# Roots from sums of squared features, last attention turns written out, and taps moved behind the key runs

## The diff under test

The sum of squares of the core's own columns and sample is no longer taken from token tiles. VectorE squares the feature tiles as they arrive, and TensorE adds them over the partitions with a matrix of ones (1/D), between the products of the first unit; ScalarE takes the roots from that sum, and TensorE turns them to the other layout with three one-column products. The early token tiles are not loaded; a fourth tile joins the halo's. There are 20 warm-up products and no longer 10. Taps ahead of the key runs go from 63 to 52, between the first runs from four times 3 to three times 3, and in the turns from 2 to 3 each. The last turns are written out in an order of their own, with small filling products, two weighings split in parts, a second buffer for the turned shares of the last head pair, and two negations of weight units moved from GpSimd to VectorE. Packing of keys signals each half.

```diff
-WARM = 10
+WARM, FILL = 20, 4
...
-GROUP_AT = {12 + 5 * g: g for g in range(GROUPS)}
+GROUP_AT = {12 + 4 * g: g for g in range(GROUPS)}
-TAPS_U, TAPS_RUN = 5, 63
-RUN_TAPS, TURN_TAPS = 3, 2
+TAPS_U, TAPS_RUN = 5, 52
+RUN_TAPS, TURN_TAPS = 3, 3
...
-            sp.dma_start(xt_s[0:DEC, :], x_t[0:DEC, 6, :]).then_inc(xt_in[3], 16)
-            for i in range(3):
-                sp.dma_start(xt_own[:, i, :], x_t[:, 3 + i, :]).then_inc(xt_in[i], 16)
...
+            sp.dma_start(xt_mid[:, :], x_t[:, 3, :]).then_inc(xt_in[1], 16)
...
+            def first_unit():
+                def sums(i):
+                    pe.wait_ge(x_squared, i + 1)
+                    for k in (2 * i, 2 * i + 1):
+                        last = pe.matmul(bank(7)[:, 0:NU], ones_d[:, :], x_sq[:, k, :], start=k == 0, stop=k == KD - 1)
+                    return last
...
+                    pe.matmul(out, wh, a_hi[:, k, C_U:NT], start=k == 0, stop=False)
+                    pe.matmul(out, wh, a_lo[:, k, C_U:NT], start=False, stop=False)
+                    if k % 2:
+                        last = sums(k // 2)
+                last.then_inc(summed, 1)
...
+            def turn_roots():
+                pe.wait_ge(rstd_ready, 1)
+                for t in range(4, VT):
+                    n = P if t < VT - 1 else DEC
+                    last = pe.matmul(bank(6)[0:n, t - 4:t - 3], rstd[0:1, t * P:t * P + n], ident[0:1, 0:1],
+                                     start=True, stop=True)
...
-                    pe.wait_ge(rcol_ready, 2)
-                    spread_roots(3, VT).then_inc(spread, 1)
+                    turn_roots()
...
-                    spread_roots(0, 3).then_inc(spread, 1)
+                    spread_roots(0, 4).then_inc(spread, 1)
...
+            pe.wait_ge(out_lo, 2)
+            fill(FILL)
+            score(12)
+            score(13)
+            turn(11)
+            fill(FILL)
+            score(14)
+            turn(12)
+            weigh(2, (1, 2, 3))
+            score(SAMPLE_TURN)
+            turn(13)
+            weigh(2, (4, 0, 5))
+            score(16)
+            turn(14)
...
+            turn(SAMPLE_TURN)
+            turn(16)
+            weigh_sample()
+            weigh(3, (1, 2, 3))
             turn_sample()
-            weigh(FT - 1)
+            weigh(3, (4, 0, 5))
...
-            root(3, 6, P)
-            root(6, 7, DEC)
+            act.activation(rstd[:, C_U:NT], bank(7)[:, 0:NU], ACT.Ln, bias=RMS_EPS).then_inc(rstd_log, 1)
+            act.wait_ge(rstd_log, 1)
+            act.activation(rstd[:, C_U:NT], rstd[:, C_U:NT], ACT.Exp, scale=-0.5).then_inc(rstd_ready, 1)
...
+            def square(i):
+                tiles = xu[:, 2 * i:2 * i + 2, :]
+                dve.wait_ge(xu_in[i], 16)
+                dve.tensor_tensor(x_sq[:, 2 * i:2 * i + 2, :], tiles, tiles, ALU.mult).then_inc(x_squared, 1)
...
-            for r in range(AHEAD):
+            for r in range(AHEAD - 1):
                 evacuate(r)
                 if r:
                     pack_low(r - 1)
-                if r < AHEAD - 1:
+                if r < AHEAD - 2:
                     taps(tapped, min(tapped + RUN_TAPS, DVE_TAPS))
                     tapped = min(tapped + RUN_TAPS, DVE_TAPS)
+            pack_low(AHEAD - 2)
+            evacuate(AHEAD - 1)
             shift(0)
...
+            shift(12)
+            shift(13)
+            normalize(12)
+            negate(W_OUT + 3)
+            shift(14)
+            normalize(13)
+            ln_centre(2)
+            ln_centre(3)
+            shift(SAMPLE_TURN)
+            normalize(14)
+            take_low(2)
+            negate(W_OUT + 4)
+            shift(16)
+            normalize(SAMPLE_TURN)
+            normalize(16)
```

More of the change, by code:

```diff
@@ L193, in build @@
         sx = place(at, "sx", [P, P])
+        pT_last = place(at, "pT_last", [P, 2, 6, OWN])
         at = region("o_room", *[[P, FT, W]] * 4)
@@ L215, in build @@
         kp = place(at, "kp", [P, 2, 2, HALO + OWN], F32R)
-        xt_own = place([start], "xt_own", [P, 3, D])
+        x_sq = place([start], "x_sq", [P, KD, NU])
         products = place([start], "products", [P, FT, OWN_S, TAPS])
@@ L222, in build @@
         start = at[0]
+        xt_mid = place([start], "xt_mid", [P, D])
         q_hi = place(at, "q_hi", [P, 2, 2, OWN], F32R)
@@ L266, in turn_before, with turned_shares @@
             return max((i for i in range(t) if BUF[i] == BUF[t]), default=None)
+        def turned_shares(n):
+            return pT_last if n == FT - 1 else pT
         def bias(h):
@@ L294, in build @@
         xh_in = [sem(f"xh_in{i}") for i in range(4)]
-        xt_in = [sem(f"xt_in{i}") for i in range(5)]
+        xt_in = [sem(f"xt_in{i}") for i in range(2)]
         cache_in = [sem(f"cache_in{i}") for i in range(3)]
@@ L405, in load_halo @@
                 sp.dma_start(xh[:, 2 * i:2 * i + 2, :], x_h[:, 2 * i:2 * i + 2, :]).then_inc(xh_in[i], 16)
-            loads(4, 6)
+            load(4)
             load_halo(0)
+            load(5)
+            load_halo(1)
             load(6)
-            load_halo(1)
             load_halo(2)
@@ L551, in _ @@
             pe.wait_ge(setup, 3)
-            for j in range(2 * FT):
-                def split_ready(k):
+            def first_unit():
+                out = bank(0)[:, 0:NU]
+                def sums(i):
[3 more added lines that the diff above has]
+                    return last
+                for k in range(KD):
                     if k == 0:
@@ L559, in split_ready @@
                     pe.wait_ge(au_lo, k + 1)
-                if j == 7:
+                    wh = w_hi[:, 0, k * P:(k + 1) * P]
+                    pe.matmul(out, wh, a_hi[:, k, C_U:NT], start=k == 0, stop=False)
[3 more added lines that the diff above has]
+                last.then_inc(summed, 1)
+                lo_wait(0)
+                for k in range(KD):
+                    last = pe.matmul(out, w_lo[:, 0, k * P:(k + 1) * P], a_hi[:, k, C_U:NT], start=False,
+                                     stop=k == KD - 1)
+                last.then_inc(unit_done, 1)
+            def turn_roots():
[4 more added lines that the diff above has]
+                                     start=True, stop=True)
+                last.then_inc(turned_root, 1)
+            first_unit()
+            for j in range(1, 2 * FT):
+                if j == 6:
+                    pe.wait_ge(rcol_ready, 1)
+                elif j == 7:
                     pe.wait_ge(rstd_ready, 1)
                 project(W_U + j, bank(j)[:, 0:NU], lambda k: a_hi[:, k, C_U:NT], lambda k: a_lo[:, k, C_U:NT],
-                        range(KD), ready=split_ready if j == 0 else None).then_inc(unit_done, 1)
+                        range(KD)).then_inc(unit_done, 1)
                 if j == 2:
-                    pe.wait_ge(rcol_ready, 2)
-                    spread_roots(3, VT).then_inc(spread, 1)
+                    turn_roots()
             for s in range(4):
@@ L667, in turn, with weigh @@
                 last.then_inc(turned, 1)
[L669 to L675, removed]
+            def weigh(n, parts=(1, 2, 3, 4, 0, 5)):
+                if parts[0] == 1:
+                    pe.wait_ge(t_copied, TURN_OF[4 * n + 3] + 1)
+                    if n:
+                        pe.wait_ge(out_lo, n)
+                for j in parts:
                     q0, q1 = {0: (0, P), 5: (P, OWN)}.get(j, (0, OWN))
@@ L678, in weigh @@
                         c = (2 * n + e) * HD
-                        last = pe.matmul(o_psum[half(e), q0:q1], v[:, j, c:c + HD], pT[:, e, j, q0:q1],
-                                         start=j == 1, stop=j == 5)
-                last.then_inc(pv_done, 1)
+                        last = pe.matmul(o_psum[half(e), q0:q1], v[:, j, c:c + HD],
+                                         turned_shares(n)[:, e, j, q0:q1], start=j == 1, stop=j == 5)
+                if parts[-1] == 5:
+                    last.then_inc(pv_done, 1)
             def weigh_sample():
@@ L733, in _ @@
             score(0)
-            for t in range(NTURN):
+            for t in range(THREE):
                 if t + AHEAD < RUNS:
@@ L741, in _, with fill @@
                     column_mean(bank(7)[:, 0:W], ones_c, ssum[:, 0:W]).then_inc(ln_mean, 1)
[L742 to L746, removed]
+                score(t + 1)
                 if t and pv_pair(t - 1) is not None:
                     weigh(pv_pair(t - 1))
-                if t == NTURN - 1:
-                    weigh_sample()
                 turn(t)
[L753 to L758, removed]
+            def fill(n):
+                for i in range(n):
+                    pe.matmul(bank(6)[:, 0:P], ones_d[:, :], ident[:, :], start=True, stop=True)
+            pe.wait_ge(out_lo, 2)
[12 more added lines that the diff above has]
+            turn(14)
+            for k in range(FT):
+                pe.wait_ge(ln_squared, k + 1)
```

(130 more changed lines are left out.)

49 lines of the change are left out of this document (20 added, 29 removed).

## What the kernel has to compute

```python
def rmsnorm(x, g):
    y = xf * lax.rsqrt(jnp.mean(xf * xf, axis=-1, keepdims=True) + RMS_EPS)
    return (y * g.astype(jnp.float32)).astype(x.dtype)
...
def conformer_conv(u_glu, conv_past, w_dw, b_dw, ln_g, ln_b):
    a, g = jnp.split(u_glu, 2, axis=-1)
    u = a * jax.nn.sigmoid(g)
    buf = jnp.concatenate([conv_past.astype(u.dtype), u], axis=1)
    y = lax.conv_general_dilated(buf, w_dw[:, None, :].astype(u.dtype), (1,), 'VALID', ...) + b_dw   # 31 taps
    y = jax.nn.silu(layernorm(y, ln_g, ln_b))
...
def trunk_layer(x, kv_past, conv_past, g_mix, w_in, ...):
    z = rmsnorm(x, g_mix) @ w_in
    q, k, v, u = jnp.split(z, [ATTN_WIDTH, 2 * ATTN_WIDTH, 3 * ATTN_WIDTH], axis=-1)
    ...
    x = x + jnp.concatenate([o_attn, o_conv], axis=-1) @ w_out
    h = rmsnorm(x, g_ffn)
    x = x + (jax.nn.silu(h @ w_gate) * (h @ w_up)) @ w_down
```

## The kernel as it stood

| | us |
|---|---|
| time, median of 3 | 408.14 |
| time of the profiled execution | 408.82 |
| span of the profiled core, the slowest | 407.0 |
| spans of the 8 cores | 401.3 to 407.0 |
| TensorE (PE) busy | 379.7 (93%) |
| VectorE (DVE) busy | 248.2 (61%) |
| ScalarE (ACT) busy | 222.6 (55%) |
| GpSimd (POOL) busy | 112.5 (28%) |

### Profiler output for the unedited kernel

One profiled execution on the slowest core, in us unless ns is written; L12 is line 12 of the kernel. 1 busy time (PEld: TensorE's weight loads), 2 busy tenths in 40 slices (PEclk: granted clock), 3 DMA queues, 4 the chain that ended last, 5 costly groups with the idle time before them and its releaser, 6 DMA issues.

```text
span 407.0 us, 7147 instructions; the slowest of 8 cores (401.3 to 407.0 us)
## 1 busy us (share of the span) xinstructions
PE 379.7 (93%) x2872; PEld 360.1 (88%) x2872; DVE 248.2 (61%) x472; ACT 222.6 (55%) x380; POOL 112.5 (28%) x77
## 2 busy tenths in 40 slices
PE   5799999997999996979998999999999999999992
PEld 4799877796999995659998999999999999999991
DVE  0839898999686758433775986445443554553532
ACT  3676477755566756362765555455454546454431
POOL 1000021120220113400004553444345424444422
PEclk9599999999799999889999999999999999999998
DMA  7999999674888699600946556555555565566612
GB/s 205 327 310 283 274 142 143 174 162 112 192 203 231 153 300 300 112 2 3 278 134 206 181 183 184 180 194 174 199 166 196 166 201 200 186 194 201 206 50 105
DMA packets 22984, 75.43 MB, mean 185 GB/s; under 512 B 3556, under 2 KB 4196, under 8 KB 22824
## 3 DMA queue, kind: packets, MB, share of 16 engines
q1 hardware_dynamic: 18056, 58.45, 45.9%
q0 software_dynamic: 4320, 15.73, 18.2%
q10 hardware_dynamic: 576, 0.80, 0.7%
HBM read 72.77 MB, written 2.45 MB: 185 GB/s over the span
## 4 chain that ended last, share of the span: by engine, by line
PE 68%; DMA 13%; DVE 9%; ACT 4%; issue 4%; POOL 1%; POOLq 0%; ACTq 0%; DVEq 0%
PE s_psum L534 9%; PE s_psum L529 9%; PE s_psum L530 9%; PE a_psum L530 6%; PE a_psum L529 6%; DMA w_hi<-w_units 6%; PE a_psum L534 6%; DVE y L1171 4%; DMA comb<-band_bias 3%; DMA w_raw<-w_units 3%; PE r_psum L529 3%; PE r_psum L530 3%; PE r_psum L534 3%; DVE y L1193 2%; PE o_psum L530 2%
## 5 line engine op out<-in xcount | busy, mean ns | idle before, releaser
L470 POOL TENSOR_TENSOR w_lo<-w_raw,w_hi 128x1024 fp32r<-128x1024 f32 x32 | 80.3, 2509 | 142.6 <-ACT w_hi L839 142.6
L839 ACT ACTIVATE w_hi<-w_raw 128x1024 fp32r<-128x1024 f32 x80 | 84.4, 1056 | 26.6 <-DMA w_raw<-w_units 26.3
L1124 DVE TENSOR_TENSOR w_lo<-w_raw,w_hi 128x1024 fp32r<-128x1024 f32 x49 | 61.1, 1249 | 36.4 <-ACT w_hi L839 30.8
L529 PE MATMUL s_psum<-f_hi,w_hi 128*128 128x260 f32 x168 | 41.6, 284 | 0.8 <-ACT w_hi L839 0.8
L530 PE MATMUL s_psum<-f_lo,w_hi 128*128 128x260 f32 x168 | 41.3, 283 | 0.0
L1171 DVE SCALAR_TENSOR_TENSOR y<-u,cst,y 128x256 f32<-128x256 f32 x80 | 33.6, 480 | 0.7
L529 PEld LDWEIGHTS s_psum<-f_hi,w_hi 128*128 128x128 f32 x168 | 31.5, 188 | 1.0 <-issue 1.0
L492 POOL DMA_DIRECT2D w_lo<-w_units x15 | 13.8, 917 | 66.0 <-ACT w_lo L844 65.4
L530 PEld LDWEIGHTS s_psum<-f_lo,w_hi 128*128 128x128 f32 x168 | 31.7, 189 | 0.0
L481 POOL DMA_DIRECT2D w_hi<-w_units x15 | 10.7, 714 | 67.9 <-PE a_psum L534 58.8
L1090 ACT ACTIVATE p_hi<-tmp 128x260 fp32r<-128x260 f32 x22 | 9.3, 422 | 35.7 <-DVE tmp L1426 35.7
(11 more groups left out here) (312 smaller groups left out, 1080.5 us busy)
## 6 DMA issues: line engine op xcount, KB each, us to landing
w_raw<-w_units SPq DMA_DIRECT2D x80, 512.0 KB, 3.7
w_hi<-w_units POOLq DMA_DIRECT2D x15, 512.0 KB, 8.6
w_lo<-w_units POOLq DMA_DIRECT2D x15, 512.0 KB, 7.7
comb<-band_bias SPq DMA_DIRECT2D x8, 640.0 KB, 10.1
xh<-x_h SPq DMA_DIRECT2D x4, 482.0 KB, 7.9
xt_own<-x_t SPq DMA_DIRECT2D x3, 512.0 KB, 12.7
xt_halo<-x_t SPq DMA_DIRECT2D x1, 1536.0 KB, 11.1
xu<-x_u SPq DMA_DIRECT2D x4, 318.0 KB, 7.6
```

Of the source, the lines that this page charges most:

```text
L470: pool.tensor_tensor(w_lo[:, n % SLOTS, :], w_raw[:, n % SLOTS, :], w_hi[:, n % SLOTS, :].bitcast(F32), ALU.subtract).then_inc(lo_done["po ...
L529: pe.matmul(out, wh, hi(k), start=start and k == kts[0], stop=False)
L839: act.activation(w_hi[:, n % SLOTS, :], w_raw[:, n % SLOTS, :], ACT.Copy).then_inc(hi_done, 1)
L1124: dve.tensor_tensor(w_lo[:, n % SLOTS, :], w_raw[:, n % SLOTS, :], w_hi[:, n % SLOTS, :].bitcast(F32), ALU.subtract).then_inc(lo_done["dve ...
```

## Expected

TensorE, busy 93% of the span, was taken to set the time. From 408.1 us: +2.5 opening sums, -5.5 earlier keys, +0.5 extra taps, -4 final turns, about 401.5 us; range 396.5 to 407.0 us.

## Measured

The kernel now needs 1.0% less time.

The kernel after takes 404.34 us (median of 4 runs, 403.97 to 406.22) against 408.79 us for the kernel before in the same session: a ratio of 0.990 with a 95% interval of 0.987 to 0.993. It is 4.45 us faster (about 4.1 us by the ratio); 6.6 us were forecast, and the time lies in the range given. Executions of 423 to 434 us, in which some cores show a lower granted clock than the others throughout, are left out of every time given here (two of the kernel before, four of one of the experiments).

The account below looks back on a forecast made before the run.

Parts of the forecast that it names:

- The start: First unit: eight column sums, 4.3 us at full clock, partly paid by ten more warm-up products; 2.5 us lost.
- The taps: Ahead of the key runs: 14 fewer taps bring VectorE 5.8 us earlier, ending TensorE's wait; 5.5 us gained.
- The extra tap in the turns: Eight turns: one more tap each, 3.3 us of VectorE, mostly under TensorE's key runs; 0.5 us lost.
- The last turns: From head 6's bias landing to the last weighing's end: written-out order cuts 23.2 to about 19 us; 4 us gained.

Follow-up runs that it names:

- the start alone: Kernel before with only squared features summed by TensorE, 20 warm-ups, no early token tiles, fourth tile beside the halo's: 411.31 and 412.80 us.

## Afterwards

### Why the forecast came out as it did

The forecast was 401.5 us, a gain of 6.6 us from 408.1 us (its terms add up to 401.6 us); the kernel took 404.3 us, a gain of 4.45 us from 408.8 us beside it. The main cause of the gain is the written-out order of the last attention turns: put alone into the kernel before, it made it 5.8 us faster (402.0 us, ratio 0.986, interval 0.980 to 0.992). Which part of it does this, the order, the split weighings, the small filling products or the negations moved to VectorE, was not separated. The other parts did not help by themselves: the start alone made it slower (411.3 and 412.8 us), and the taps' places alone changed nothing measurable (408.35 us).

- **The start: near in size by luck, wrong in mechanism.** The forecast gave 2.5 us lost, because eight column sums on TensorE would cost 4.3 us at the full clock and a longer warm-up would pay for part. The sums did measure 1.07 us a pair, 4.3 us in all, but the first unit ended at 18.6 us and not at 18.4 us: TensorE was waiting for features there, and the sums filled the gaps. With 10 warm-ups and not 20 it ended at 18.9 us, at no cost in time, though seven cores then stood at 0.50 to 0.67 from 9 to 12 us. The step that failed is pricing added work in full on an engine that was not full: from 9 to 15 us of the kernel before it was busy with products 3.1 to 3.4 of 6 us on the three cores read. The start alone does cost 3.0 us at turn 11 and about 3.9 us in time, elsewhere: the third weight unit that is cast in flight takes 16.2 us to land and not 12.0 us (medians) beside busier transfers, ScalarE comes to the tap products behind it 3.0 us later, and VectorE and the first score come late with them. What makes the transfers slower was not separated.
- **The taps: direction right, two terms taken from one core.** 5.5 us were to come from a wait of 3.9 us for VectorE's keys and 1.5 us at the low clock behind it. Both are the slowest core's. At the median of eight the wait is 2.7 us. The clock behind it was low on five cores, and from the first score to turn 1 four of these took 0.5 us more than the three at the full clock, the slowest 1.2 us more. With the taps' places alone changed, 1.6 us of the wait stayed on every core, the first score came 1.3 us earlier and turn 11 0.6 us, and the time gained nothing measurable (ratio 0.998, 0.995 to 1.002). With the start's change and the last turns it looks different: turn 11 is at 159.8 us with the start alone and at 155.7 us in the whole change, 4.1 us apart. But the whole change also packs the fourth keys ahead of the fifth evacuation, and signals each half of a packing. How much of the 4.1 us is the taps and how much is that was not tried.
- **The extra tap in the turns: right.** 0.5 us were given; with the taps alone the stretch from turn 1 to turn 11 grew from 46.1 to 46.7 us.
- **What was left out: a transfer takes the place of the wait.** ScalarE negates two weight units in the first turns. TensorE now came to turn 1 3.0 us earlier, but the second of the units landed at 113.4 us and not at 112.2 us (medians), and ScalarE stood up to 1.8 us for the first and 2.0 to 3.1 us for the second. Negating one turn later brought turn 4 from 124.5 to 122.7 us.
- **The last turns: right in kind, too small, and then cut.** 23.2 us on the slowest core, from the landing of head 6's bias to the end of the last weighing, were to become 19 us, with some 16 us of TensorE's work in them. From turn 11 to that end, where cores can be compared, it was 22.7 us before at the median. It becomes 16.7 to 17.3 us wherever the bias is there in time, 5.4 to 6 us less; one such core has TensorE busy 15.9 of 16.7 us at the full clock, the slowest core before 17.7 of 23.2 us at a mean of 0.85. On four cores of the whole change it took 18.4 to 21.2 us, and on these the shift of the turn that needs the bias had waited 1.7 to 3.0 us for it. The forecast had said that this wait would stay. It was 0.4 us on the core that it read, and what it missed is that it grows as the turns get quicker, because the transfer stands behind 2 MB of cache. Issued ahead of the cache, it landed after 5.9 us and not 14.3 us (slowest cores), no core waited, and the kernel took 401.95 us, 1.4 to 2.4 us less, by which run it is set against.

The sum, from the parts measured alone: start +3.9 us, taps -0.65 us (by the ratio, and within noise), last turns -5.8 us give -2.6 us. The whole change gained 4.45 us, about 2 us more. The further 3.5 us at turn 11 that taps and packing bring when the start's change is there would make it -6 us, and the late bias takes 1.4 to 2.4 us of that. The start's share rests on two runs, so this is an account and not a proof: it closes to about a microsecond.

### What to carry to other kernels

Price a wait, and a stretch at the low clock, from all cores, not from the slowest one of one trace, and before counting on it look for the next transfer that the work will run into: a transfer that is issued late in a queue, behind others, does not come earlier by as much as the engines do. In a stage in which short turns on three engines depend on each other, order two turns ahead and cut the long products into pieces that fit the gaps; here the whole of this was worth more than all the work that was moved, though its parts were not tried singly. Measure each part alone where several are changed at once: one part here cost two thirds of what another brought.

### What the runs showed of the hardware

The low clock at the start was not shared by the cores: from 12 to 16 us of the kernel before, core 0 was granted 1.00 and the other seven 0.50, with the same instructions. Core 0's row (busy times and counts of TensorE, its weight loads, VectorE, ScalarE and GpSimd; then the granted clock, the DMA share and GB/s):

```profile
12.00:16.00 4.00, 3.07 (x12) 3.10 (x13) 4.00 (x8) 2.88 (x4) 0.00 (x0) 1.00 1.00 338
```

It cost next to nothing: the first unit ended at 18.4 us on core 0 and at 17.5 to 18.7 us on six of the seven others (20.1 us on the last). Half the clock where an engine waits for its input is not half the pace.

A cast weight unit of 512 KB took 14.12 us from the start of its transfer to its landing in the first turns of after, against 9.1 us at the median of all such units of that core (8.6 us in the kernel before). A bias of 640 KB behind two cache transfers of 1 MB each took 14.27 us; ahead of them it took 5.9 us.
